# Attention in a hybrid encoder layer: the product of probabilities and values streams the columns of one head, not of two

**Profile.** The page is one execution under the profiler, slowest core; times in us unless marked ns, Lnnn a source line. Parts: engine busy times, 40 slices in busy tenths (PEclk is TensorE's granted clock), DMA queues, the critical chain, the costliest instruction groups (busy, mean ns, idle before and its releaser), DMA issues.

```text
span 864.2 us, 10856 instructions
## 1 busy us (share of the span) xinstructions
PE 765.3 (89%) x3884; PEld 591.1 (68%) x3884; DVE 475.4 (55%) x664; ACT 334.0 (39%) x519; POOL 276.3 (32%) x274
## 2 busy tenths in 40 slices
PE   4999999999999998999992699999999999999500
PEld 3877888998677777888882477776667777667300
DVE  5337122211456565635447477677777767777177
ACT  5520000001356676412221455555554554554032
POOL 0000000000277864421012235444444544452146
PEclk9999999998999999999995699999999999999855
DMA  8813010219910101136229469999999999993195
GB/s 314 300 44 97 1 49 7 86 49 122 242 38 26 34 30 61 62 106 266 88 86 377 149 227 362 378 365 367 371 351 354 356 374 353 367 364 127 51 394 207
DMA packets 47744, 172.88 MB, mean 200 GB/s; under 512 B 11714, under 2 KB 22227, under 8 KB 39124
## 3 DMA queue, kind: packets, MB, share of 16 engines
q1 hardware_dynamic: 38484, 155.51, 50.0%
q0 software_dynamic: 9216, 16.80, 5.4%
HBM read 161.52 MB, written 27.54 MB: 219 GB/s over the span
## 4 chain that ended last, share of the span: by engine, by line
PE 86%; DVE 5%; DMA 3%; issue 2%; ACT 2%; POOL 0%; SPq 0%; POOLq 0%; ACTq 0%; DVEq 0%
PE bank L368 17%; PE bank L369 17%; PE bank L370 17%; PE bank L1523 13%; PE bank L1383 5%; PE bank L1485 3%; PE bank L1364 3%; PE bank L1356 2%; PE bank L1333 2%; PE bank L1452 1%; DVE fin L1126 1%; DMA y_pair<-y_rows 1%; PE bank L1306 1%; PE bank L1508 1%; PE bank L1444 1%
## 5 line engine op out<-in xcount | busy, mean ns | idle before, releaser
L1081 DVE TENSOR_TENSOR gu_lo<-gu_raw,gu_hi 128x2048 fp32r<-128x2048 f32 x64 | 146.2, 2287 | 53.3 <-ACT gu_hi L728 53.2
L1168 POOL TENSOR_TENSOR bm<-mask,bias_g 128x384 f32<-128x384 f32 x64 | 57.8, 929 | 210.3 <-DMA mask<-c_mask 180.1
L728 ACT ACTIVATE gu_hi<-gu_raw 128x2048 fp32r<-128x2048 f32 x64 | 122.3, 1914 | 0.0
L368 PE MATMUL bank<-gu_hi,xgT_hi 128*128 128x512 f32 x256 | 116.5, 455 | 4.0 <-DVE xgT_lo L1087 4.0
L1523 PE MATMUL bank<-dn_raw,hidT 128*128 128x512 f32 x256 | 115.2, 593 | 1.3 <-DVE y_sb L1095 1.3
L370 PE MATMUL bank<-gu_hi,xgT_lo 128*128 128x512 f32 x256 | 102.1, 399 | 0.0
L369 PE MATMUL bank<-gu_lo,xgT_hi 128*128 128x512 f32 x256 | 102.1, 399 | 0.0
L1216 POOL TENSOR_TENSOR idx_y<-slot_all,zero_i 128x1 uint32<-128x1 uint32 x32 | 59.2, 1849 | 83.7 <-DVE y_sb L1095 83.7
L1523 PEld LDWEIGHTS bank<-dn_raw,hidT 128*128 128x128 f32 x256 | 46.2, 190 | 47.5 <-issue 47.4
L368 PE MATMUL bank<-xT_hi,w_hi 128*128 128x512 f32 x160 | 64.2, 401 | 11.8 <-DVE w_lo L848 11.8
L369 PE MATMUL bank<-xT_lo,w_hi 128*128 128x512 f32 x160 | 63.3, 396 | 0.0
(11 more groups left out here) (210 smaller groups left out, 1435.0 us busy)
## 6 DMA issues: line engine op xcount, KB each, us to landing
gu_raw<-w_gu SPq DMA_DIRECT2D x32, 2048.0 KB, 14.4
dn_raw<-w_dn SPq DMA_DIRECT2D x32, 1024.0 KB, 8.9
y_pair<-y_rows SPq DMA_DIRECT2D x8, 1024.0 KB, 13.5
w_raw<-w_in SPq DMA_DIRECT2D x6, 1024.0 KB, 5.7
xT_raw<-xT SPq DMA_DIRECT2D x8, 512.0 KB, 8.7
x_in<-x SPq DMA_DIRECT2D x8, 512.0 KB, 12.4
vk<-v_rows SPq DMA_DIRECT2D x32, 128.0 KB, 16.3
wo_raw<-w_out SPq DMA_DIRECT2D x16, 256.0 KB, 2.9
```

The costliest lines, as they stand in the source:

```text
L368: pe.matmul(dst, hi, rhi, start=first, stop=False)
L728: act.activation(gu_hi[h_at][:, 4 * j:4 * j + 4, :], gu_raw[r][:, 4 * j:4 * j + 4, :], ACT.Copy).then_inc(gu_hi_set, 1)
L1081: dve.tensor_tensor(gu_lo[r][:, 4 * j:4 * j + 4, :], gu_raw[r][:, 4 * j:4 * j + 4, :], gu_hi[h_at][:, 4 * j:4 * j + 4, :].bitcast(f32), AL ...
L1168: pool.tensor_tensor(bm[:, m % 3, :].rearrange("p (r w) -> p r w", w=KC), mask[:, q, :].rearrange("p (r w) -> p r w", w=KC), view, ALU.sub ...
```

**Old kernel.**

- median of 3 runs: 866.36 us (865.14 to 866.49)
- profiled execution, its own time: 866.4 us
- profiled execution, span: 864.2 us
- TensorE matmul busy: 765.3 us (89%)
- TensorE weight load busy: 591.1 us (68%)
- VectorE, ScalarE, GpSimd busy: 475.4, 334.0, 276.3 us
- mean granted TensorE clock: 0.943
- `values` (L1383), matmul: 54.6 us in 384 records, mean 279 ns
- `values` (L1383), weight load: 48.5 us in 384 records, mean 194 ns

**Computes.**

```python
def row_block(r):
    rs = jnp.clip(r - kh // 2, 0, rows - kh)
    k_win = k_rows[:, :, col_idx]          # 8 x 16 neighbours of each token
    v_win = v_rows[:, :, col_idx]
    ...
    s = jnp.einsum('bchd,bicjhd->bhcij', q_row, k_win).astype(jnp.float32) * scale
    s = s + bias.astype(jnp.float32)[None]
    p = jax.nn.softmax(s.reshape(b, h, GRID_W, kh * WIN_W), axis=-1)
    ...
    return jnp.einsum('bhcij,bicjhd->bchd', p, v_win)
```

**Patch.** Each head's product reads and writes the 64 columns of its own head. Before, heads 0 to 6 took the 64 columns of the next head as well, and head 7 its own only. The weights (`pT`), the number of matmuls, their order and all waits stay as they are.

```diff
                 wait_pT(pe, m)
 
 
-                part = slice(hd * DH, min((hd + 2) * DH, DM))
+                part = slice(hd * DH, (hd + 1) * DH)
                 for j in range(3):
                     last = pe.matmul(bank[5 + q % 2][:, part], pT[:, m % 2, j * P:(j + 1) * P],
                                      vk[:, 4 * (a + j) + b, part], start=(j == 0), stop=(j == 2))
```

**Outcome.** Change in run time: +0.91%.

The kernel with the change takes 872.88 us (median of 6 runs, 871.95 to 876.86), against 865.78 us for the kernel before in the same series (865.04 to 866.49). The ratio is 1.0091, with a 95% interval of 1.0076 to 1.0107: 0.9% slower, where 865.7 us was forecast.

What follows compares the result with a forecast made beforehand. TensorE was taken to bound the product's stage, 236 to 341 us. Shorter last streams ahead of scores, at most 30 x 0.053 = 1.6 us, were estimated at 0.7 us: 866.4 - 0.7 = 865.7 us, range 864.3 to 867.0 us.

Steps and rivals of the forecast that it cites:

- TensorE bounds the stage: Stage with this product, 236 to 341 us: TensorE sets its end, busy 77.71 of 81 us from 260 us on.
- Inside a product nothing is gained: Narrow and wide products of the stage: the weight load sets the pace, near 0.11 us a record, so no gain.
- At the end of a product up to 53 ns are gained: Last stream of products ahead of scores: shorter by 53 ns, about 30 times, at most 1.6 us, estimate 0.7 us.
- The clock stays at 1.00: TensorE's granted clock in the product's stage: stays at 1.00, since transposes and scores stay; a lower clock was held unlikely.
- two more low stretches of about 2 us each: Rival, in the product's stage: thinner streams add two low-clock stretches, time near 870 us; slower by over 0.2% had 0.08.
- The price: Cost given to added low-clock stretches like that from 236 to 240 us: about 2 us each, two making near 870 us.
- all now runs at 1.00 there: Claim on the product's stage before the change: TensorE's clock is at 1.00, a reason to hold added low stretches unlikely.
- The 870 us of this rival: Time if thinner streams add two low-clock stretches of about 2 us each; slower by over 0.2% had 0.08.

**Why the prediction was wrong.**

The main cause of the slower time is TensorE's granted clock at the start of the attention. In both profiled executions it fell to 1.2 GHz near 236 us, behind a wait of 1.71 us; with the products narrowed it stayed there for 17 us (to 253 us) and not for under 4 us. Tile 0, the first eight of the 64 products, so took 30.91 us from its first product to the transposes of its output (267.22 - 236.31), where it took 25.24 us before (261.58 - 236.34). That is 5.7 of the 6.7 us between the profiled executions. An estimate from span and mean clock agrees that the clock makes the difference and not added work: 864.2 x 0.943 = 815 us of full-speed time before, 870.9 x 0.934 = 813 us after.

That the narrow products of this one place cause the loss is shown both ways: with the change in tile 0 alone the kernel took 871.14 us, 0.78% over before; with tile 0 wide and all others narrow it took 865.68 us, 0.06% over before and within the uncertainty; with just the first four of the 64 products wide, 865.21 us, 0.08% over and again within it. The mean clock went the same way: 0.934 to 0.938 in the four runs with tile 0 alone narrow, 0.941 to 0.943 in the ten with it alone wide.

How these products act on the clock is open. The wait of 1.71 us stood ahead of tile 0 in all eight profiled executions, and the clock fell near 236 us in three of them. With tile 0 alone narrow it fell at 242 us instead and stayed low for 10 us; with tile 0 or just the first four products wide the profiled executions show no fall in tile 0 at all. So the runs show that narrow products there add time at the low clock, by a later return or by a fall of their own, and not that they only delay a return.

Point by point:

- *TensorE bounds the stage.* Right. It is busy 77.4 of 81 us at full clock after as well.
- *Inside a product nothing is gained, since the weight load sets the pace.* Right. The records start every 0.11 us in a narrow product (280.09, 280.20, 280.31 us) as in a wide one (287.52, 287.63, 287.74 us). The sixteen records with one streamed column, in the kernel before, keep the same pace: 1.77 us from their first start to the scores behind them, 0.11 us each. That leaves the weights of 128x128, which all three have in common.
- *At the end of a product up to 53 ns are gained, but only ahead of the scores, some 30 times: at most 1.6 us, an estimate of 0.7 us.* The size of one gain was right, the place a little too narrow. Summed over the starts in tiles 1 to 5, the 15 products ahead of scores gave 0.79 us, and the five ahead of the transposes of a tile's output gave 0.26 us. Ahead of the transposes of probabilities 0.05 us can be seen too (0.61 for 0.67 us), but the 20 places gave only 0.11 us together, as TensorE then waited longer for probabilities (3.2 for 2.9 us in all), and another 0.17 us went back between transposes and products. With roundings the sum is 0.98 us, 0.2 us a tile. Seven such tiles make 1.4 us, twice the 0.7 us of the estimate and within its bound of 1.6 us.
- *The clock stays at 1.00, as transposes and scores stay; two more low stretches of about 2 us each would give 870 us; slower gets a chance of 0.08.* This is the step that failed. Two things were misjudged. The price took the low stretch as having a fixed length, and asked only whether another would be added; but one was already there, at 236 to 240 us, and the changed work stood right in it. It grew from 3.4 to 17 us, which is 6.8 us more of full-speed time lost. And "all now runs at 1.00 there" was read from 260 us on, not from 236 us, where the change begins. The 870 us of this rival came near the 872.9 us measured by luck: it added two short stretches, where tile 0 lost 5.7 us to one long one.

A second low stretch, in the first 4 us of the output projection, cost 1.64 us in the profiled execution (4.47 us behind at its start, 6.11 us behind at the transposes inside it). It also appears with tile 0 wide and with tile 7 wide, and in other runs not at all: how much of it belongs to the change is open. With tiles 0 and 7 both wide the kernel took 863.68 us, but its runs spread over 6 us.

The block of sixteen one-column records in tile 0 (eight matmuls that sum squares) seems to have a share too. With that block moved four steps later the narrow kernel took 868.34 us, 0.40% over before. With seven of its eight matmuls left out it took 864.93 us, 0.12% under before and within the uncertainty; the work left out explains about 1.5 us (14 of 16 records of a block of 1.7 us), the rest of the 0.9% goes with the clock, whose mean was 0.943 to 0.947 in five of the ten runs. Yet the profiled run of the same kernel (869.61 us) had 17 us at 1.2 GHz, so the block is not needed for a long stretch; that it makes one more frequent is read from times and mean clocks alone. In the kernel before the same block stands behind wide products, and the clock was up already at 240 us.

What decides the moment of the return can't be read from these runs; they show only that TensorE's busy time in the profile does not tell it. It was 12.00 of 12 us from 240 to 252 us, at 1.2 GHz after and at 2.4 GHz before. The Trainium skill, "TensorE: Matmul & The Clock Gate", Part 1, says that "activity releases the throttle". The kernel before agrees: its clock rose at about 239.6 us, with TensorE 2.00 us busy of 2. The changed kernel does not: with the same busy share its clock stayed at 1.2 GHz until 253 us, so here the measurement stands against a reading of busy time as such activity.

**What to carry to other kernels.**

Before thinning out TensorE's work, look at the granted clock in stretches of 1 or 2 us where that work begins, not at the mean of the stage. Where the clock is low, or low in some runs, columns that seem to be waste may be what keeps it up: here four products of twice the needed width, at 0.05 us each, were worth about 7 us. Narrow the stream elsewhere if at all; where weight loads set the pace, half the columns gave 0.05 us for each product of three matmuls.

**What was not expected of the hardware.**

- TensorE ran for 17 us at 1.2 GHz (236 to 253 us) with no idle time in the profile from 238 us on (the profile models the ends of matmuls), in a mixture of scores of 384 columns, transposes of 128 columns, products of 64 and the block of one column.
- Executions with the same work up to tile 0 differ in where the clock falls. The fall near 236 us came in the three of eight whose transposes behind the wait of 1.71 us began latest (235.00 to 235.15 us, the others at 234.07 to 234.59 us). With the first tile wide it was missing (1.00 from 236 to 256 us), and a low stretch in the projection appeared (0.86 over 340 to 352 us); the median came out within 0.1% of the kernel before.
- The clock also fell with no wait just before it: at 242 us with tile 0 alone narrow, where TensorE's last wait had ended at 238.8 us, and at 248 us with the one-column block moved, where it had ended at 238.3 us. The block had begun 1.4 us before the first of these falls and ended 0.5 us before the second.
- A stretch at the low clock can cost less than the clock lost in it. In the kernel before 1.7 us of full-speed time was lost in tile 0, which took 25.24 us; in the kernel with tile 0 wide none was lost, and it took 24.62 us (260.27 - 235.65), since TensorE then waited 0.83 us for a copy of probabilities that the low clock had hidden.
